# A mixture-of-experts loop with 65 steps of finer places in place of 72

## The chip, the cores and the metric

One core of a Trainium2 chip. The metric is the device time of one execution in microseconds (us), lower is better.

## The reference

Two streams (512 prompt tokens, 64 sample tokens) pass one layer of attention with three kinds of heads, and then a mixture of experts. That second half is what matters here: a router takes the 8 best of 64 small SwiGLU experts for each of the 576 tokens, and each token's result is the gated sum of its 8 experts and one shared expert:

```python
s = jax.nn.sigmoid((t @ w_router[l]).astype(jnp.float32))
_, sel = lax.top_k(s + b_router[l].astype(jnp.float32), TOP_K)
g = jnp.take_along_axis(s, sel, axis=-1)
g = g / jnp.sum(g, axis=-1, keepdims=True) * ROUTED_SCALE
...
out = (jax.nn.silu(t @ w_s_gate[l]) * (t @ w_s_up[l])) @ w_s_down[l]
...
    hid = jax.nn.silu(a) * u * gates[:, es, None]
    out = out + jnp.einsum('nef,efd->nd', hid, w_e_down[l, es])
```

There are 576 x 8 = 4608 pairs of a token and an expert. Any routing has to come out right, not only that of these inputs.

## The kernel before

The program is written engine by engine, with semaphores set by hand. The first half (projections and attention) and the router run up to about 610 us of the span. What follows is the loop over the experts.

**Units and places.** The pairs of one expert are cut into units of 32 tokens (`PART`). The program's order is fixed before the routing is known, so it consists of *places*, each of which stands for a run of units that use the same weights. There are 64 ranked places: the expert with the n-th most tokens gets the place of rank n, with `CAPACITY[n // 8]` units. What an expert has beyond them goes to *over places* (`BEYOND` units each, `N_OVER` of them), as many as the worst routing needs (`most_beyond`); an over place that no expert needs stays empty, and its units are computed on zeros and thrown away. `BLOCK` is the order of one eighth of the places, and it is repeated `N_BLOCKS` times. The order gives 288 units, and four units make one of 72 steps (`N_STEPS`).

**One step** on TensorE, in the loop that calls `gate_up`, `turn_hidden`, `turn_x` and `down`: gate-up of step i (64 matmuls, L2063: four units side by side), the turn of step i-1's hidden block (L2069), the turn of step i+1's tokens (L2045), and the down product of step i-1 (16 matmuls, L2081). ScalarE and VectorE copy and multiply in between (`x_half`, `silu`, `hidden`, `out_half`).

**Weights** of one expert are 1536 KB and lie in one of eight slots of the on-chip memory, five for ranked places and three for over places. `assign_slots` gives each place the slot of its kind that falls free first. `gate_up` waits for the loads of all places of its step. A load waits until the slot's last user's down product is done (`wait_slot_free`). Ranked loads go out on SyncE's queue in the order of places (L939), over loads are indirect transfers that GpSimd issues (`load_over`, L1181); an index beyond the experts makes a row's transfer move nothing.

**GpSimd's order** in the loop is fixed too: at step i the gather of the tokens of step i+4 (L1172, four buffers), the over loads whose slot falls free with step i-1, then the scatter of the results of step i-1 to DRAM (L1189, three buffers). Its transfers share one queue.

**VectorE's side work.** Between its copies VectorE adds the shared expert (`add_shared`), finds the gates, and builds 40 diagonal matrices of gates, one per step (`gate_of_rank`, L2590 and L2592). After the loop TensorE sums each token's eight rows with those.

**Tables.** GpSimd writes the constant tables for the routing (L1128 to L1158), two iotas for each entry of `BLOCK`, ahead of the loop.

Of the kernel before, what the change touches and what calls it, by code (L numbers as in the profile page):

```python
# [11 lines left out]
ALU = mybir.AluOpType  # L12
# [26 lines left out]
PART = 32  # L39
CAPACITY = (8, 4, 3, 3, 2, 2, 1, 1)  # L40
BEYOND, N_OVER = 2, 48


def most_beyond():


    n_all = (N_PROMPT + N_SAMPLE) * TOP_K
    level = [0] + list(range(1 + PART, N_PROMPT + N_SAMPLE + 1, PART))
    most = np.full((len(level), n_all + 1), -1000)
    most[0, 0] = 0  # L50
    for rank in reversed(range(N_EXPERTS)):
        so_far = np.maximum.accumulate(most, axis=0)
        for i, n in enumerate(level):
            over = -(-max(n - PART * CAPACITY[rank // 8], 0) // (PART * BEYOND))
            most[i] = -1000
            most[i, n:] = so_far[i, :n_all + 1 - n] + over
    return most.max()
# [3 lines left out]

BLOCK = (("rank", 0), ("rank", 4), ("over", 0), ("rank", 3), ("over", 1), ("over", 2), ("rank", 1), ("rank", 7),
         ("over", 3), ("rank", 2), ("rank", 6), ("rank", 5), ("over", 4), ("over", 5))
N_BLOCKS = 8

# [20 lines left out]

SHARED_AT, GATES_AT = 2, 16

RANK_SLOTS, OVER_SLOTS = (0, 1, 2, 3, 7), (4, 5, 6)


FIRST_FREE = {1: -5, 2: -4, 3: -3, 7: -2, 0: -1, 4: -3, 5: -2, 6: -1}
SLOT7_END = N_STEPS - 6


def assign_slots():

    free, loads, holds, slot_for = dict(FIRST_FREE), {s: 0 for s in FIRST_FREE}, {s: None for s in FIRST_FREE}, {}
    loads[0] = 1
    for i, (kind, _, first) in enumerate(PLACES):  # L100
        last = (first + PLACE_OF.count(i) - 1) // 4
        among = [s for s in (RANK_SLOTS if kind == "rank" else OVER_SLOTS) if s != 7 or last < SLOT7_END]
        s = min(among, key=lambda n: free[n])
        slot_for[i] = (s, loads[s], holds[s])
        free[s], loads[s], holds[s] = last, loads[s] + 1, i
    return slot_for, holds


SLOT_FOR, SLOT_LAST = assign_slots()

END_ORDER = (4, 0, 1, 2, 3)
# [202 lines left out]
def build(nc, io):  # L314

    ctx = ExitStack()
    with ctx:
# [108 lines left out]
        def after(name):  # L426
            return (places[name][1] + 31) // 32 * 32
# [29 lines left out]
        assert places["diag_s"][1] <= places["sh_rows"][1]  # L457

        slot4 = at("slot4", [P, WIDE], places["h2_t"][0])
        slot5 = at("slot5", [P, WIDE], after("slot4"))  # L460
# [46 lines left out]
        lists = at("lists", [P, len(LIST_TILES), PART], after("value"))  # L507
        strict = at("strict", [P, NT], after("lists"), BF16, 2)
        ident_bf = at("ident_bf", [P, P], after("strict"), BF16, 2)
        before = at("before", [N_EXPERTS, N_EXPERTS], after("ident_bf"))  # L510
        before_bf = at("before_bf", [N_EXPERTS, N_EXPERTS], after("before"), BF16, 2)
        row_of = at("row_of", [N_EXPERTS, P], after("before_bf"))
        row_end = at("row_end", [P, 1], after("row_of"))
        key_col = at("key_col", [N_EXPERTS, 1], after("row_end"))
# [26 lines left out]
        minus_no = at("minus_no", [1, N_EXPERTS], after("by_64"), BF16, 2)  # L541
        assert places["minus_no"][1] <= places["xt"][1]
        assert max(b for _, b in places.values()) <= nc.sbuf_usable_end
        slots = [slot0, slot1, slot2, slot3, slot4, slot5, slot6, slot7]

# [54 lines left out]

        slot_in = [sem(f"slot_in{i}") for i in range(8)]
        x_got_in = [sem(f"x_got_in{i}") for i in range(4)]
# [193 lines left out]
        def wait_slot_free(eng, place):  # L796

            n, _, last = SLOT_FOR[place]
            if last is not None:
                eng.wait_ge(d_full, 2 * (last_step_of(last) + 1))  # L800
            elif n in (2, 3):
                eng.wait_ge(wo_full, 10)
            elif n in (4, 5):
                eng.wait_ge(su_full, 4)
            elif n in (0, 6):
                eng.wait_ge(sd_full, 10)
            elif n == 7:
                eng.wait_ge(wo_added, 10)
                eng.wait_ge(h2_ready, 5)

        def out_bank(i):
# [63 lines left out]
        def _(sp):  # L875
# [35 lines left out]
            for s in range(2):  # L911
                sp.dma_start(g1_bc[:, s, :], mod_rows_of(0, s)).then_inc(g1_in, 16)
            for s in range(2):
                sp.dma_start(sc2_bc[:, s, :], mod_rows_of(2, s)).then_inc(sc2_in, 16)

# [4 lines left out]
            for s in range(2):  # L920
                sp.dma_start(sh2_bc[:, s, :], mod_rows_of(1, s)).then_inc(sh2_in, 16)
            sp.dma_start(r_w[:, :, :], io["w_router"][0].rearrange("(k p) n -> p k n", p=P)).then_inc(r_in, 16)
# [62 lines left out]
        def _(pool):  # L985
# [156 lines left out]

            for c in range(CAPACITY[0]):
                made(g.memset(rank_end[:, c:c + 1], float(8 * len([n for n in CAPACITY if n > c]))))

# [984 lines left out]
        def _(dve):  # L2130
# [255 lines left out]
            dve.wait_ge(x5_in, 32)  # L2386
            dve.wait_ge(g1_in, 32)
            dve.wait_ge(sc2_in, 32)
            dve.wait_ge(sh2_in, 32)

# [183 lines left out]
            def add_shared(t):  # L2574
# [128 lines left out]
```

## Time and profile before

| what | value |
|---|---|
| median of 3 runs | 1178.49 us (1176.5 to 1181.91) |
| span of the profiled execution | 1174.5 us (no other time of it is listed) |
| TensorE busy | 1064.8 us (91%) |
| VectorE, ScalarE, GpSimd busy | 42%, 31%, 30% |
| chain that ended last: TensorE's share | 82% |
| of it gate-up (L2063), down (L2081), turn of tokens (L2045) | 22%, 11%, 5% |
| all DMA over the span | 238.83 MB, 203 GB/s |

The chain that ended last is followed back from the last instruction, at each point to what released it. Where it stays on TensorE for a stretch, the length of that stretch is TensorE's own work. A wait that the profile puts down to "issue" has no instruction of another engine behind it. The granted clock is TensorE's: 1.00 is 2.4 GHz and 0.50 is 1.2 GHz.

### The profile page before, as it was taken

The page shows a single profiled execution, that of the slowest core. Times are in us where ns is not written, and L with a number is a line of the kernel's source. Part 1 is how long each engine was busy: PE and PEld are TensorE (multiplying, and loading weights), DVE is VectorE, ACT ScalarE, POOL GpSimd, SP SyncE. Part 2 cuts the span into 40 slices and gives each one's busy share as a digit, 9 for nine tenths or more (in the row PEclk, how much of TensorE's full clock was granted, in tenths as well). Part 3 has the DMA queues.
Part 4 walks back from the last instruction along what each step waited for, and adds up shares of the span by engine and source line. Part 5 has one row for each costly group of instructions (what it writes and reads, how often), then busy time and mean ns, then how long its engine had stood idle before and what let it go on. Part 6 is the DMA issues. An engine that isn't in the chain of part 4 may idle for free.

```text
span 1174.5 us, 24457 instructions
## 1 busy us (share of the span) xinstructions
PE 1064.8 (91%) x9716; PEld 647.3 (55%) x9716; DVE 498.6 (42%) x1249; ACT 368.1 (31%) x898; POOL 358.0 (30%) x411
## 2 busy tenths in 40 slices
PE   4899998899789977799899999999999999997596
PEld 1798896566674544445455555555555555553242
DVE  5427892154116556444632744333333332221146
ACT  5434431244235467511122222222222222221111
POOL 2233423332321124230222443444343434442000
PEclk9799998899899977799889999999999999998799
DMA  9322225664235000030174898979797979785496
GB/s 362 145 75 80 85 83 192 205 218 174 65 133 193 1 1 2 1 118 36 45 300 161 284 401 267 386 262 388 264 384 265 378 271 374 263 317 177 113 402 262
DMA packets 58417, 238.83 MB, mean 203 GB/s; under 512 B 22670, under 2 KB 22750, under 8 KB 46270
## 3 DMA queue, kind: packets, MB, share of 16 engines
q1 hardware_dynamic: 27792, 181.20, 41.6%
q0 software_dynamic: 30512, 56.06, 13.5%
q8 instruction: 78, 1.28, 0.4%
q14 instruction: 35, 0.29, 0.1%
HBM read 292.05 MB, written 47.40 MB: 289 GB/s over the span
## 4 chain that ended last, share of the span: by engine, by line
PE 82%; DMA 7%; DVE 3%; ACT 3%; issue 3%; POOL 2%; SPq 0%; DVEq 0%; POOLq 0%; ACTq 0%
PE bank L2063 22%; PE bank L2081 11%; PE bank L2045 5%; PE bank L1548 5%; PE bank L1550 5%; PE bank L1549 5%; PE bank L1871 4%; PE bank L2123 3%; PE bank L1654 2%; PE bank L1576 2%; DMA ada_third<-in_w_ada 2%; PE bank L1965 2%; PE bank L2069 2%; DMA w_stage<-in_w_in 1%; PE bank L1799 1%
## 5 line engine op out<-in xcount | busy, mean ns | idle before, releaser
L2063 PE MATMUL bank<-slot,xt 128*32 128x256 f32 x4608 | 264.8, 382 | 11.7 <-issue 9.9
L2063 PEld LDWEIGHTS bank<-slot,xt 128*32 128x32 f32 x4608 | 152.7, 111 | 139.8 <-issue 56.6
L1548 PE MATMUL bank<-h_hi,w_hi 128*128 128x288 f32 x464 | 142.4, 307 | 0.0
L2081 PE MATMUL bank<-slot,hid_t 128*32 128x512 f32 x1152 | 138.5, 598 | 0.7 <-ACT hid_t L1513 0.7
L1549 PE MATMUL bank<-h_lo,w_hi 128*128 128x288 f32 x464 | 139.0, 300 | 0.0
L1550 PE MATMUL bank<-h_hi,w_lo 128*128 128x288 f32 x464 | 138.8, 299 | 0.0
L1507 ACT ACTIVATE sg<-bank 128x128 f32<-128x128 f32 x72 | 20.0, 278 | 279.7 <-PE bank L2063 279.7
L2566 DVE TENSOR_TENSOR hid<-sg,bank 128x128 f32<-128x128 f32 x72 | 20.7, 288 | 187.9 <-ACT sg L1507 179.7
L777 POOL TENSOR_TENSOR w_lo<-w_stage,w_hi 128x1024 fp32r<-128x1024 f32 x28 | 67.1, 2395 | 106.8 <-ACT w_hi L1244 106.7
L1548 PEld LDWEIGHTS bank<-h_hi,w_hi 128*128 128x128 f32 x464 | 89.8, 194 | 12.1 <-issue 11.8
L1172 POOL DMA_INDIRECT x_got<-x_dram,idx_tok x72 | 73.4, 1019 | 63.9 <-DVE idx_tok L2543 36.8
L1189 POOL DMA_INDIRECT pair_dram<-out_rows,idx_pair x48 | 48.7, 1014 | 135.6 <-DVE out_rows L2572 123.3
L1549 PEld LDWEIGHTS bank<-h_lo,w_hi 128*128 128x128 f32 x464 | 89.8, 193 | 0.0
L1550 PEld LDWEIGHTS bank<-h_hi,w_lo 128*128 128x128 f32 x464 | 89.4, 193 | 0.0
L1181 POOL DMA_INDIRECT slot<-in_w_moe,idx_w x48 | 49.4, 1030 | 116.5 <-PE bank L2081 45.9
L2045 PE MATMUL bank<-ident,x_got 128*128 128x128 f32 x576 | 74.8, 273 | 0.0
L2560 DVE COPY xt<-bank 128x512 f32<-128x512 f32 x72 | 49.8, 692 | 43.1 <-PE bank L2045 43.0
L2045 PEld LDWEIGHTS bank<-ident,x_got 128*128 128x128 f32 x576 | 65.1, 141 | 1.2 <-issue 1.2
L2081 PEld LDWEIGHTS bank<-slot,hid_t 128*32 128x32 f32 x1152 | 30.1, 109 | 56.0 <-issue 54.9
L2572 DVE COPY out_rows<-bank 128x512 f32<-128x512 f32 x48 | 33.2, 692 | 58.8 <-PE bank L2081 55.6
L1871 PE MATMUL bank<-w_out_sb,o_t 128*128 128x512 f32 x108 | 46.8, 592 | 0.0
L1439 ACT ACTIVATE squares<-x 128x1024 f32<-128x1024 f32 (+1 forms) x10 | 10.6, 1057 | 113.7 <-DVE x L2640 57.5
(397 smaller groups left out, 1544.1 us busy)
## 6 DMA issues: line engine op xcount, KB each, us to landing
slot<-in_w_moe SPq DMA_DIRECT2D x65, 1536.0 KB, 11.6
w_stage<-in_w_ada SPq DMA_DIRECT2D x32, 512.0 KB, 5.3
pairs<-pair_dram SPq DMA_DIRECT2D x16, 1024.0 KB, 10.2
w_stage<-in_w_in SPq DMA_DIRECT2D x29, 512.0 KB, 3.7
resid<-in_w_ada SPq DMA_DIRECT2D x2, 2048.0 KB, 13.3
w_out_sb<-in_w_out SPq DMA_DIRECT2D x1, 4096.0 KB, 14.3
o_t<-in_x_t SPq DMA_DIRECT2D x4, 576.0 KB, 5.7
feat<-in_w_ada SPq DMA_DIRECT2D x1, 2048.0 KB, 17.9
```

What stands on the lines that cost most here:

```text
L777: e.tensor_tensor(w_lo[:, n % 2], staged(("w", n)), w_hi[:, n % 2].bitcast(F32), ALU.subtract)\
L1172: g.indirect_dma_start(x_got[:, i % 4, :], None, x_dram, bass.IndirectOffsetOnAxis(ap=idx_tok[:, i:i + 1], axis=0), bounds_check=NT - 1, o ...
L1181: g.indirect_dma_start(slot_of(i)[:, :], None, io["w_moe"].rearrange("e p w -> (e p) w"), bass.IndirectOffsetOnAxis(ap=idx_w[:, u:u + 1], ...
L1189: g.indirect_dma_start(pair_dram, bass.IndirectOffsetOnAxis(ap=idx_pair[:, i:i + 1], axis=0), out_rows_of[i % 3], None, bounds_check=NT * ...
L1548: mm(out, hi_w, hi_x, start=first, stop=False)
L1549: mm(out, hi_w, lo_x, start=False, stop=False)
L1550: return mm(out, lo_w, hi_x, start=False, stop=last)
L1871: ins = mm(out_bank(i)[0:n, :], o_t[:, k, c0:c0 + n], w_out_sb[:, k, 512 * c:512 * c + 512], start=(k == 0), stop=(k == KD - 1), skip_grou ...
L2045: ins = nc.tensor.transpose(bank[k // 4][:, P * (k % 4):P * (k % 4) + P], x_got[:, i % 4, P * k:P * k + P], ident[:, :])
L2063: ins = mm(bank[2 + i % 2][r, 0:2 * P], xt[:, i % 2, k, r], slot_of(place_no)[:, 2 * P * k:2 * P * (k + 1)], start=(k == 0), stop=(k == KD ...
L2081: ins = mm(bank[4 + 2 * (i % 2) + c][r, :], hid_t[:, i % 2, r], slot_of(place_no)[:, 2 * D + 512 * c:2 * D + 512 * c + 512], start=True, s ...
L2560: v.tensor_copy(xt[:, i % 2, 4:8, :], bank[1][:, :].rearrange("p (k c) -> p k c", k=4)).then_inc(xt_dve, 1)
```

## The change

An over place now takes one unit instead of two, and there are 72 of them instead of 48. Ranked places come in 16 classes of four instead of eight classes of eight. That makes 260 units and 65 steps; the order of places is another one, and `BLOCK` is a quarter of it. Two more slots serve over places, from step 8 on and not in the last steps. They take the memory of the shared expert's rows and of the diagonals, so VectorE keeps only the gate of each rank per step (from step 18), and writes the 40 diagonals late, ten in each of four steps from step 60 (`DIAG_AT`). Some constants move to other memory, and three semaphores of the modulation rows become one.

```diff
-CAPACITY = (8, 4, 3, 3, 2, 2, 1, 1)
-BEYOND, N_OVER = 2, 48
+N_BLOCKS = 4
+CAPACITY = (11, 8, 4, 4, 3, 3, 2, 2, 2, 2, 1, 1, 1, 1, 1, 1)
+BEYOND, N_OVER = 1, 72
...
-            over = -(-max(n - PART * CAPACITY[rank // 8], 0) // (PART * BEYOND))
+            over = -(-max(n - PART * CAPACITY[rank // N_BLOCKS], 0) // (PART * BEYOND))
...
-BLOCK = (("rank", 0), ("rank", 4), ("over", 0), ("rank", 3), ("over", 1), ("over", 2), ("rank", 1), ("rank", 7),
...
-N_BLOCKS = 8
+BLOCK = (("over", 15), ("over", 6), ("rank", 3), ("over", 17), ("rank", 5), ("rank", 15), ("over", 16), ("over", 3),
...
-SHARED_AT, GATES_AT = 2, 16
-
-RANK_SLOTS, OVER_SLOTS = (0, 1, 2, 3, 7), (4, 5, 6)
-
-
-FIRST_FREE = {1: -5, 2: -4, 3: -3, 7: -2, 0: -1, 4: -3, 5: -2, 6: -1}
-SLOT7_END = N_STEPS - 6
+SHARED_AT, GATES_AT = 2, 18
+
+RANK_SLOTS, OVER_SLOTS = (0, 1, 2, 3, 7), (4, 5, 6, 8, 9)
+
+
+ADDED_AT = SHARED_AT + 5
+FIRST_FREE = {1: -5, 2: -4, 3: -3, 7: -2, 0: -1, 4: -3, 5: -2, 6: -1, 8: ADDED_AT, 9: ADDED_AT}
+SLOT_END = {7: N_STEPS - 3, 8: N_STEPS - 5, 9: N_STEPS - 5}
...
-        among = [s for s in (RANK_SLOTS if kind == "rank" else OVER_SLOTS) if s != 7 or last < SLOT7_END]
+        among = [s for s in (RANK_SLOTS if kind == "rank" else OVER_SLOTS) if last < SLOT_END.get(s, N_STEPS)]
...
+DIAG_AT = max((PLACES[SLOT_LAST[s]][2]) // 4 for s in (8, 9)) + 1
+assert DIAG_AT + 4 <= N_STEPS
...
-        diag = at("diag", [P, 4, TOP_K, P], L0)
+        slot8 = at("slot8", [P, WIDE], after("x_got"))
+        slot9 = at("slot9", [P, WIDE], after("slot8"))
+        diag = at("diag", [P, 4, TOP_K, P], places["slot8"][0])
...
-        wout_in, x5_in, g1_in, sc2_in, sh2_in, g2_in, r_in = (
-            sem("wout_in"), sem("x5_in"), sem("g1_in"), sem("sc2_in"), sem("sh2_in"), sem("g2_in"), sem("r_in"))
+        wout_in, x5_in, mod_in, g2_in, r_in = sem("wout_in"), sem("x5_in"), sem("mod_in"), sem("g2_in"), sem("r_in")
...
+            elif n in (8, 9):
+                eng.wait_ge(shared_added, 2)
...
-                if SLOT_FOR[n][2] is None:
+                if SLOT_FOR[n][2] is None and FIRST_FREE[SLOT_FOR[n][0]] < 0:
                     load_over(n)
...
-                    if SLOT_FOR[n][2] is not None and last_step_of(SLOT_FOR[n][2]) == i - 1:
+                    s, _, last = SLOT_FOR[n]
+                    if i - 1 == (FIRST_FREE[s] if last is None else last_step_of(last)):
                         load_over(n)
...
-                if t == 4:
+                if t in (4, 3):
                     ins.then_inc(shared_added, 1)
-                    dve.wait_ge(shared_added, 1)
+                    dve.wait_ge(shared_added, 1 if t == 4 else 2)
...
-                v.tensor_scalar(diag_of(t, r), ident[0:n, 0:n], g, None, ALU.mult).then_inc(diag_ready, 1)
+
+            def diag_of_rank(t, r):
+                n = tokens(t)[1]
+                v.tensor_scalar(diag_of(t, r), ident[0:n, 0:n], rank_gate[0:n, t, r:r + 1], None, ALU.mult)\
+                    .then_inc(diag_ready, 1)
...
+                if i == DIAG_AT:
+                    for s in (8, 9):
+                        dve.wait_ge(d_full, 2 * (last_step_of(SLOT_LAST[s]) + 1))
+                for j in range(10 * (i - DIAG_AT), 10 * (i - DIAG_AT) + 10) if DIAG_AT <= i < DIAG_AT + 4 else ():
+                    diag_of_rank(*divmod(j, TOP_K))
```

What this does to the engines' orders is seen best at two places. The first is GpSimd's order in the middle of the loop. Before, a step has at most two over loads, and their slots (slot 4 is `slot_66` here, slots 5 and 6 `slot_67` and `slot_78`) alternate in a fixed pattern:

```order
L1172 DMA x_got<-x_dram,idx_tok 128x1024
L1181 DMA slot_66<-in_w_moe,idx_w 128x3072
L1189 DMA pair_dram<-out_rows,idx_pair 4608x1024
L1172 DMA x_got<-x_dram,idx_tok 128x1024
L1189 DMA pair_dram<-out_rows,idx_pair 4608x1024
L1172 DMA x_got<-x_dram,idx_tok 128x1024
L1181 DMA slot_67<-in_w_moe,idx_w 128x3072
L1181 DMA slot_78<-in_w_moe,idx_w 128x3072
L1189 DMA pair_dram<-squares,idx_pair 4608x1024
```

Now, behind the gathers for steps 52 and 53 (slots 4, 5, 6, 8 and 9 are `slot_68`, `slot_69`, `slot_80`, `slot_64` and `slot_65`):

```order
L1183 DMA x_got<-x_dram,idx_tok 128x1024
L1192 DMA slot_64<-in_w_moe,idx_w 128x3072
L1200 DMA pair_dram<-squares,idx_pair 4608x1024
L1183 DMA x_got<-x_dram,idx_tok 128x1024
L1192 DMA slot_68<-in_w_moe,idx_w 128x3072
L1192 DMA slot_69<-in_w_moe,idx_w 128x3072
L1192 DMA slot_65<-in_w_moe,idx_w 128x3072
L1200 DMA pair_dram<-out_rows,idx_pair 4608x1024
```

Up to three over loads now stand between a gather and the scatter behind it, and the first of these groups is for step 50, which comes three steps after the step that frees its slot.

The second place is VectorE, where the diagonals went. Before, from step 16 on, each step has a gate and its diagonal (the indices of a later part of the tokens stand behind them here):

```order
L2566 TENSOR_TENSOR hid<-sg,bank 128x128
L2560 COPY xt<-bank 128x512
L2572 COPY out_rows<-bank 128x512
L2590 SCALAR_TENSOR_TENSOR rank_hit,rank_gate<-rank_rows,gates 128x64
L2592 TENSOR_SCALAR diag<-ident,rank_gate 128x128
```

Now, at steps 60 and 61:

```order
L2576 TENSOR_TENSOR hid<-sg,bank 128x128
L2570 COPY xt<-bank 128x512
L2582 COPY squares<-bank 128x512
L2605 TENSOR_SCALAR diag<-ident,rank_gate 128x128 x10
L2576 TENSOR_TENSOR hid<-sg,bank 128x128
L2570 COPY xt<-bank 128x512
L2582 COPY out_rows<-bank 128x512
L2605 TENSOR_SCALAR diag<-ident,rank_gate 128x128 x10
```

The gates keep one instruction per step, and the diagonals stand in tens, behind the copy of the results and ahead of the next hidden block.

## Rows read from the trace of the kernel before

**Rows 1.** Page, busy tenths in 40 slices of the span, TensorE and DMA.

```profile
PE   4899998899789977799899999999999999997596
DMA  9322225664235000030174898979797979785496
```

**Rows 2.** Chain of waits, part of one step: start us, us, what.

```profile
653.27 1.85 PE bank L2081 x16
655.12 3.45 PE bank L2063 x64
```

**Rows 3.** Timeline of PE, gate-up of steps 4, 5, 69 to 71: start, us, what, idle before.

```profile
648.50 3.64 PE L2063 MATMUL bank<-slot,xt 128*32 128x256 f32 x64
654.94 3.64 PE L2063 MATMUL bank<-slot,xt 128*32 128x256 f32 x64
...
1070.91 3.64 PE L2063 MATMUL bank<-slot,xt 128*32 128x256 f32 x64
1084.95 6.46 PE L2063 MATMUL bank<-slot,xt 128*32 128x256 f32 x64 [7.41 <-issue]
1094.21 3.64 PE L2063 MATMUL bank<-slot,xt 128*32 128x256 f32 x64
```

**Rows 4.** Waits, 620 to 1100: total us, times, longest us.

```profile
PE bank L2063 <- issue: 9.9, 5, 7.4
```

**Rows 5.** Windows: us, busy of each engine, PEclk, DMA share, GB/s.

```profile
681.00:739.00 58.00, 57.28 (x809) 31.30 (x805) 24.56 (x51) 14.43 (x35) 24.20 (x24) 1.00 0.90 333
739.00:797.50 58.50, 57.46 (x797) 31.19 (x789) 18.26 (x54) 14.75 (x36) 24.18 (x24) 1.00 0.87 324
```

**Rows 6.** DMA, 741 to 760.

```profile
DMA packets 1823, 7.65 MB, mean 403 GB/s; under 512 B 875, under 2 KB 875, under 8 KB 1364
```

**Rows 7.** Lines L1181 (GpSimd's weight loads), then L939 (SyncE's), whole span.

```profile
DMA to landing us min/median/max: 2.1/7.9/13.6
DMA to landing us min/median/max: 6.5/11.6/16.2
```

**Rows 8.** Line L1181, the load at 649.5 and its landing.

```profile
L1181 POOL DMA_INDIRECT slot<-in_w_moe,idx_w x1: 1922/1922/1922, 649.5 to 649.5; - x1
DMA to landing us min/median/max: 7.7/7.7/7.7
```

**Rows 9.** Line L1181, the load at 1059.1, then that at 748.8.

```profile
DMA to landing us min/median/max: 2.1/2.1/2.1
DMA to landing us min/median/max: 11.9/11.9/11.9
```

**Rows 10.** Timeline of POOL, two loads in a row.

```profile
1039.74 0.99 POOL L1181 DMA_INDIRECT slot<-in_w_moe,idx_w  x1 [3.33 <-PE bank L2081]
1041.03 0.99 POOL L1181 DMA_INDIRECT slot<-in_w_moe,idx_w  x1 [0.30 <-issue]
```

**Rows 11.** Timeline of PE, two pauses; windows behind the second and that of rows 3.

```profile
760.59 3.66 PE L2063 MATMUL bank<-slot,xt 128*32 128x256 f32 x64 [1.04 <-issue]
346.26 1.32 PE L1779 MATMUL bank<-feat,bias 128*128 128x384 f32 x2 [2.34 <-POOL bias L1075]
346.60:350.00 3.40, 3.40 (x9) 1.94 (x8) 1.70 (x5) 1.21 (x3) 0.57 (x2) 0.50 0.99 359
1080.40:1090.70 10.30, 5.75 (x56) 3.15 (x60) 0.00 (x0) 0.00 (x0) 0.00 (x0) 0.50 0.82 309
```

**Rows 12.** Timelines of POOL (tables) and DVE (a diagonal and what follows).

```profile
508.08 0.24 POOL L1153 IOTA unit_rank<- 64x64 f32 x1
515.44 0.19 POOL L1156 IOTA unit_start<- 1x16 f32 x1
562.66 0.58 POOL L1162 MEMSET x_got<- 128x576 f32 x1 [47.02 <-PE bank L1861]
747.58 0.29 DVE L2592 TENSOR_SCALAR diag<-ident,rank_gate 128x128 f32<-128x128 f32 x1
750.47 0.29 DVE L2566 TENSOR_TENSOR hid<-sg,bank 128x128 f32<-128x128 f32 x1 [2.61 <-ACT sg L1507]
```

More of the change, by code:

```diff
@@ L60 @@
 assert most_beyond() <= N_OVER
-BLOCK = (("rank", 0), ("rank", 4), ("over", 0), ("rank", 3), ("over", 1), ("over", 2), ("rank", 1), ("rank", 7),
-         ("over", 3), ("rank", 2), ("rank", 6), ("rank", 5), ("over", 4), ("over", 5))
-N_BLOCKS = 8
+BLOCK = (("over", 15), ("over", 6), ("rank", 3), ("over", 17), ("rank", 5), ("rank", 15), ("over", 16), ("over", 3),
+         ("rank", 9), ("rank", 2), ("over", 5), ("over", 10), ("rank", 8), ("rank", 13), ("over", 7), ("rank", 1),
+         ("over", 14), ("over", 9), ("rank", 11), ("over", 13), ("rank", 4), ("over", 0), ("rank", 10), ("over", 11),
+         ("rank", 7), ("over", 8), ("over", 12), ("rank", 0), ("rank", 14), ("over", 4), ("rank", 6), ("over", 2),
+         ("over", 1), ("rank", 12))
 def units_of(kind, k):
@@ L453, in build @@
         sh_rows = at("sh_rows", [P, 5, D], L0)
-        diag = at("diag", [P, 4, TOP_K, P], L0)
+        slot8 = at("slot8", [P, WIDE], after("x_got"))
+        slot9 = at("slot9", [P, WIDE], after("slot8"))
+        diag = at("diag", [P, 4, TOP_K, P], places["slot8"][0])
         diag_s = at("diag_s", [P, TOP_K // 2, N_SAMPLE], after("diag"))
-        assert places["diag_s"][1] <= places["sh_rows"][1]
-        slot4 = at("slot4", [P, WIDE], places["h2_t"][0])
+        assert places["diag_s"][1] <= places["slot9"][1]
+        slot4 = at("slot4", [P, WIDE], after("slot9"))
         slot5 = at("slot5", [P, WIDE], after("slot4"))
@@ L507, in build @@
         lists = at("lists", [P, len(LIST_TILES), PART], after("value"))
-        strict = at("strict", [P, NT], after("lists"), BF16, 2)
-        ident_bf = at("ident_bf", [P, P], after("strict"), BF16, 2)
+        ident_bf = at("ident_bf", [P, P], after("lists"), BF16, 2)
         before = at("before", [N_EXPERTS, N_EXPERTS], after("ident_bf"))
         before_bf = at("before_bf", [N_EXPERTS, N_EXPERTS], after("before"), BF16, 2)
-        row_of = at("row_of", [N_EXPERTS, P], after("before_bf"))
-        row_end = at("row_end", [P, 1], after("row_of"))
+        row_end = at("row_end", [P, 1], after("before_bf"))
         key_col = at("key_col", [N_EXPERTS, 1], after("row_end"))
@@ L541, in build @@
         minus_no = at("minus_no", [1, N_EXPERTS], after("by_64"), BF16, 2)
-        assert places["minus_no"][1] <= places["xt"][1]
+        row_of = at("row_of", [N_EXPERTS, P], after("minus_no"))
+        strict = at("strict", [P, NT], after("row_of"), BF16, 2)
+        assert places["strict"][1] <= places["xt"][1]
         assert max(b for _, b in places.values()) <= nc.sbuf_usable_end
-        slots = [slot0, slot1, slot2, slot3, slot4, slot5, slot6, slot7]
+        slots = [slot0, slot1, slot2, slot3, slot4, slot5, slot6, slot7, slot8, slot9]
         consts = sem("consts")
@@ L599, in build @@
         shared_added = sem("shared_added")
-        slot_in = [sem(f"slot_in{i}") for i in range(8)]
+        slot_in = [sem(f"slot_in{i}") for i in range(len(slots))]
         x_got_in = [sem(f"x_got_in{i}") for i in range(4)]
@@ L911, in _ @@
             for s in range(2):
-                sp.dma_start(g1_bc[:, s, :], mod_rows_of(0, s)).then_inc(g1_in, 16)
+                sp.dma_start(g1_bc[:, s, :], mod_rows_of(0, s)).then_inc(mod_in, 16)
             for s in range(2):
-                sp.dma_start(sc2_bc[:, s, :], mod_rows_of(2, s)).then_inc(sc2_in, 16)
+                sp.dma_start(sc2_bc[:, s, :], mod_rows_of(2, s)).then_inc(mod_in, 16)
             sp.wait_ge(c_normed, 3)
@@ L920, in _ @@
             for s in range(2):
-                sp.dma_start(sh2_bc[:, s, :], mod_rows_of(1, s)).then_inc(sh2_in, 16)
+                sp.dma_start(sh2_bc[:, s, :], mod_rows_of(1, s)).then_inc(mod_in, 16)
             sp.dma_start(r_w[:, :, :], io["w_router"][0].rearrange("(k p) n -> p k n", p=P)).then_inc(r_in, 16)
@@ L1143, in _ @@
             for c in range(CAPACITY[0]):
-                made(g.memset(rank_end[:, c:c + 1], float(8 * len([n for n in CAPACITY if n > c]))))
+                made(g.memset(rank_end[:, c:c + 1], float(N_BLOCKS * len([n for n in CAPACITY if n > c]))))
             made(g.iota(more_end[:, :], pattern=[[64 * PART * BEYOND, N_MORE]], base=0, channel_multiplier=0, **iota))
@@ L2386, in _ @@
             dve.wait_ge(x5_in, 32)
-            dve.wait_ge(g1_in, 32)
-            dve.wait_ge(sc2_in, 32)
-            dve.wait_ge(sh2_in, 32)
+            dve.wait_ge(mod_in, 3 * 32)
             def stream(t):
```

## The prediction

> **What bounds the kernel now.** I read the page first: TensorE is busy 91% of the span, and from slice 23 to 36 TensorE is full, while the DMA row stands at 7 to 9 [rows 1]. That stretch is the loop over the experts' steps. The chain of waits shows what one step is: down 1.85 and gate-up 3.45 [rows 2], between them the two turns, and no other engine. The starts of gate-up on TensorE's timeline are 6.44 us apart (648.50 and 654.94 [rows 3]). So the loop costs steps times 6.44 us, plus whatever makes a gate-up wait. The list of waits has that: gate-up's matmuls were held by "issue" five times, 9.9 us in all, 7.4 of it once [rows 4]. The once is step 70 [rows 3]: its load goes into the slot of step 68 and can only be asked for when the step before it ends. "Issue" is a weight load here: no engine's instruction stands behind it.
>
> The windows show the second resource close by. One block of nine steps moves 324 GB/s at a DMA share of 0.87 [rows 5], and where loads pile up (741 to 760) they move 403 GB/s [rows 6].
>
> **What the change removes.** Seven steps: 7 x 6.44 = **-45.1 us**. The order of places has no load with less than one whole step of notice near the end, so the 7.41 us go, and with them the half clock that followed: step 71's gate-up began 9.26 us after step 70's, 2.82 more than 6.44 [rows 3]. The other four pauses, 2.5 us, I take as gone and count their successors below. Together **-57.8 us**.
>
> **What it adds: notice.** I call lead the number of whole steps between the end of a slot's last down product, which is the start of the gate-up two steps on, and the gate-up that needs the new contents. From the tables of places and slots: before, the fills ahead of the loop apart, 46 loads have lead 2, one has lead 0, none lead 1. After, one has lead 0 (an over place into the slot of step 0, needed in step 2) and 27 have lead 1: 22 over places and 5 ranked ones. A load with lead 1 has 6.44 us.
>
> What a load takes is in two rows: GpSimd's 2.1 to 13.6, median 7.9, SyncE's 6.5 to 16.2, median 11.6 [rows 7]. Which value applies depends on what stands in the queues. Most over places bring nothing: counted by the reference's router on its own inputs, 7 of 48 hold tokens before, 13 of 72 after. Even so such a load is not free. With one ranked load issued in the same moment, the load at 649.5 landed in 7.7 us [rows 8]. GpSimd had issued it 1.0 us after the slot fell free (648.50 [rows 3]), and it landed at 657.2; with lead 1, gate-up at 654.94 would have waited 2.3 us. The median of 7.9 says the same: 7.9 + 1.0 - 6.44 = 2.5. With SyncE's queue empty a load lands in 2.1 us, behind three ranked loads in 11.9 [rows 9]. A ranked load at its fastest, 6.5 [rows 7], and 1.0 of wake-up, miss 6.44 by 1.0.
>
> Now the steps with lead 1 or 0, each priced by the row that it is nearest to. A pause delays every later need as well, so steps 3, 5, 9, 10, 35 and 44, just behind another pause, get nothing.
> - Step 2, lead 0: 1.0 of wake-up and a landing between 2.1 and 7.7: 3.1 to 8.7, I take 5, somewhat nearer to the quiet row since few loads are out yet.
> - Steps 4, 6, 8, 17, 27, 43, 50, 51 and 60, one or two ranked loads just issued: 0 (quiet queue) to 6.5 (11.9 + 1.0 - 6.44); I take the load of rows 8, which stood just so, 2.3: 20.7.
> - Steps 11 and 34, a burst ahead and up to three over loads in a row on GpSimd, which spends 1.3 us on each (1039.74 and 1041.03 [rows 10]): 2.3 to 6.5, I take 5: 10.
> - Steps 38 and 54, a ranked load: 1.0 each: 2.0.
> - Loads with lead 2 in the fuller queues, and a late gather or two: as before 2.5.
>
> Sum **+40.2**. The burst prices are not rare. Sixteen and a quarter steps (one block) now carry 16 ranked and 3.25 filled over loads of 1536 KB, and 1152 token rows of 4 KB read and written: 30.3 + 9.4 = 39.7 MB in 104.7 us, 379 GB/s, 94% of the 403 that the full stretch shows [rows 6]. Before it was 324 [rows 5].
>
> **The clock.** A pause of 1.04 us in the loop [rows 11] left it whole, since the window around it shows 1.00 [rows 5]; one of 2.34 us in the attention stage and that of 7.41 us were each followed by a stretch at 0.50, which is 1.2 GHz [rows 11]. The one price that the loop shows is 2.82 us. Twelve of the pauses above are over 2 us (step 2, the nine, 11 and 34). Bounds: none loses it, 0; all do, 34. I take six, **+17**, since 2.3 lies at the edge of what these rows cover.
>
> **What costs nothing.** GpSimd's 40 further table iotas at 0.29 us from start to start (25 from 508.08 to 515.44) end at about 527 instead of 515.6, and its next work waits until 562.66 anyway [rows 12]; without that cover they would add 12 us. The 40 diagonals move from one per step to ten per step in four late steps: 10 x 0.29 = 2.9 us, in a place where VectorE idles 2.61 [rows 12]; what hangs over is 0.3 us on the hidden block, which TensorE takes a gate-up (3.45) later. The new wait ahead of them asks for a down product that VectorE's copy has already waited for. Merged semaphores on the modulation rows: the last one was awaited already. GpSimd's 24 more over loads against 14 fewer gathers and scatters: 1.3 us each, its share of a step goes from 3.5 to 4.1 of 6.44; a scatter may slip, and three output buffers cover it. After the loop nothing changes.
>
> **Sum:** -57.8 + 40.2 + 17 = -0.6 us. The rows are of an execution with a span of 1174.5; the runs' median is 1178.49, 4.0 above. I add the difference to the median: **1178 us**, no change. A measurement of this kernel tells a change from none at about 0.5%, 5.9 us.
>
> **Rivals.**
> *Faster: empty loads stay quiet.* For it: places without tokens outnumber the others 59 to 13, and 2.1 us plus 1.0 is well inside 6.44. Against it: the median load, 7.9 [rows 7], misses 6.44, and the whole loop's queues are busier than before. If half the nine and the two meet an idle queue, the loads cost 5 + 10.4 + 5 + 2 + 2.5 = 24.9 and three pauses lose the clock, 8.5: -24.4, **1154 us**.
>
> *Slower: the clock goes at each pause.* The place is gate-up behind a late load, the price 2.82 us a time, and it decides against the change from seven pauses on. If all twelve lose it and the two bursts cost 6.5 each: -57.8 + 43.2 + 34 = +19.4, **1198 us**. For it: both pauses of over 2 us in the rows lost it [rows 11]. Against it: a step stretched by the slow clock gives the next load more time. The Trainium skill (TensorE: Matmul & The Clock Gate, "HAM oscillation — how this bites in real kernels") tells of kernels that wait for a transfer at every tile and start each tile at the low clock; that would be this rival, and the half clock behind the 7.41 us agrees.
>
> *Slower: bytes.* If the queues could not hold 379 GB/s over a block, gate-up would follow the DMA. At the 333 GB/s that the fullest window of a whole block shows [rows 5], a block takes 119 us instead of 104.7, and the loop 58 us more in place of the late loads: -57.8 + 58 + some clock, 3 = +3, **1182 us**. Against it stand 403 GB/s over 19 us [rows 6]. The Trainium skill (DMA: Bandwidth & Descriptors, "Specifications") gives one core some 358 GB/s of HBM: by that figure, an estimate, a block takes 111 us and the loop 25 us more. The stretch at 403 speaks against that limit here, with one core at work.
>
> **Chances.** The forecast gets 0.32, the quiet loads 0.34, the clock at each pause 0.26, the bytes 0.08; the last falls half within 0.5% and half above. That makes faster 0.34, the same 0.36, slower 0.30. The forecast alone reaches from 1172 to 1184. Cases of both signs hold most of the chance, so for eight in ten I take in both and cut their far tails: 1156, close to the quiet loads' time, to 1196, close to the clock's.
>
> **What would show it.** Gate-up on 65 steps, still 6.44 apart where nothing is late; pauses "issue" before gate-up at steps 2, 11 and 34 first, 30 to 45 us in all instead of 9.9; stretches at half clock in a loop that now has one; DMA near 380 GB/s in its windows. I am wrong on the price if the over loads land in 2 to 5 us throughout, wrong on the clock if pauses of 2 to 3 us leave it whole, and wrong on the mechanism if TensorE waits for gathers or scatters instead of weights.

## The result, and the profile after

| | before | after |
|---|---|---|
| median (range) | 1177.49 us (1173.08 to 1181.91) | 1196.07 us (1190.09 to 1203.05) |
| span of the profiled execution | 1174.5 us | 1196.8 us |
| loop, first gate-up to last down's end | 479.3 us | 498.7 us |
| steps | 72 | 65 |
| gate-ups and turns held over 0.3 us, in the loop | 9.9 us, 5 times | 56.9 us, 16 times |
| gate-ups that ran partly at half clock | 1 | 9 |

The change made the kernel **slower by 1.6%** (ratio 1.0163, 95% interval 1.0116 to 1.0211; measured again beside the last runs 1195.25 us, 1.0102, 1.0055 to 1.0150). That 1195.25 is the median of four executions, one of which ran in a slow state; the ratio leaves it out. The forecast was 1178, no change. Steps are counted from 0 here, as in the prediction; the first and third expectations below count theirs from 1.

The page's slices, TensorE, its granted clock and DMA, against [rows 1]:

```profile
PE   3899998899789977899897877899979988999496
PEclk9899998899889977899799888999999999999799
DMA  9322326554162000120166876989897989789596
```

TensorE is no longer full in the loop (slices 21 to 38): eight of its slices show 7 or 8, and in three of those the clock shows 8. The waits of the loop, against [rows 4]: total us, times, longest.

```profile
PE bank L2075 <- issue: 34.7, 10, 6.6
PE bank L2075 <- DMA slot<-in_w_moe,idx_w: 21.3, 7, 8.9
PE bank L2057 <- DMA x_got<-x_dram,idx_tok: 2.0, 1, 2.0
```

Gate-up is now L2075. All but 2.0 us are waits for weights. What one looks like is on TensorE's timeline (start, length, what, idle before), steps 7 and 8, and 10 to 12:

```profile
683.26 3.64 PE L2075 MATMUL bank<-slot,xt 128*32 128x256 f32 x64
...
696.51 5.69 PE L2075 MATMUL bank<-slot,xt 128*32 128x256 f32 x64 [6.63 <-issue]
...
711.45 3.64 PE L2075 MATMUL bank<-slot,xt 128*32 128x256 f32 x64
727.01 5.80 PE L2075 MATMUL bank<-slot,xt 128*32 128x256 f32 x64 [8.93 <-DMA slot<-in_w_moe,idx_w]
735.71 3.66 PE L2075 MATMUL bank<-slot,xt 128*32 128x256 f32 x64
```

Step 8 waits 6.63 us, and its gate-up then takes 5.69 instead of 3.64: the granted clock, 1.00 from 685 to 689, is 0.50 (1.2 GHz) from 696.5 to 700.0, behind a wait in which TensorE ran no matmul. Undisturbed steps are 6.44 us apart, as before. The weights that step 8 waits for are those of over place 36, which holds no tokens. The timelines of SyncE and GpSimd show in what company its load was asked for:

```profile
684.39 1.83 SPq L950 DMA_DIRECT2D slot<-in_w_moe  x2
```

```profile
684.76 1.46 POOL L1192 DMA_INDIRECT slot<-in_w_moe,idx_w  x1 [2.32 <-DVE squares L2582]
686.53 1.02 POOL L1200 DMA_INDIRECT pair_dram<-squares,idx_pair  x1 [0.31 <-issue]
687.85 1.02 POOL L1183 DMA_INDIRECT x_got<-x_dram,idx_tok  x1 [0.30 <-issue]
```

Two ranked loads go out beside it. The DMA view, 687 to 689 us and then 689 to 694 us (queue, kind: packets, MB, share of 16 engines; q1 is SyncE's, q0 GpSimd's):

```profile
q1 hardware_dynamic: 59, 0.72, 93.1%
```

```profile
q1 hardware_dynamic: 164, 1.81, 98.4%
q0 software_dynamic: 164, 0.03, 3.2%
```

From 687 to 689 GpSimd's queue moves nothing, and its next packet starts at 689.7, 5 us after the issue of the load; from 689 to 694 both queues move 164 packets each. Sorted into the 16 engines by their starts and lengths, the packet records read like this on three of them (R a 12288-byte packet of a ranked load, 460 ns; s its end mark; E a 4-byte packet of GpSimd's queue, 9 ns; T a token row):

```
2T 1E  8R 1s 4E 1s  1E 1R 1E 1R 1E 1R 1E 1R 1E 1R 1E 1R 1E 1R 1E 1R 1E 1s ...
2T 1E  8R 1s 5E  1R 1E 1R 1E 1R 1E 1R 1E 1R 1E 1R 1E 1R 1E 1s ...
3T 1E  8R 1s 6E  1R 1E 1R 1E 1R 1E 1R 1E 1R 1E 1R 1E 1R 1E 1R ...
```

First some 8 packets an engine pass, which is one whole ranked load, and then the queues take turns, packet for packet: each 4-byte packet waits for one of 460 ns. So a load that brings nothing took 11.6 us, to 696.3. The Trainium skill (DMA: Bandwidth & Descriptors, "Queues, rings and completion order") has an engine drain a whole packet of some 9 to 17 descriptors from one queue before it goes to the next. That would be the 8R at the start, but not the turns of one and one behind them; the measurement decides.

### The profile page after: what moved, and what is told of

Its sections match the earlier page's. It is cut to its first block, busy times and chain, and to the rows that moved or that the text cites. A ratio compares the mean times of both kernels' runs of the same rounds, so it can differ in the third digit from the quotient of the medians.

```text
span 1196.8 us, 23155 instructions
## 1 busy us (share of the span) xinstructions
PE 1033.9 (86%) x9093; PEld 627.2 (52%) x9093; DVE 482.7 (40%) x1228; ACT 355.9 (30%) x870; POOL 375.2 (31%) x464
## 2 busy tenths in 40 slices
DMA packets 59851, 248.18 MB, mean 207 GB/s; under 512 B 23342, under 2 KB 23422, under 8 KB 46942
## 4 chain that ended last, share of the span: by engine, by line
PE 72%; DMA 13%; issue 5%; DVE 4%; ACT 3%; POOL 2%; SPq 0%; DVEq 0%; POOLq 0%; ACTq 0%
PE bank L2075 17%; PE bank L2093 9%; DMA slot<-in_w_moe,idx_w 5%; PE bank L1560 5%; PE bank L1562 4%; PE bank L1561 4%; PE bank L2057 4%; PE bank L1883 4%; PE bank L2135 3%; PE bank L1666 2%; DMA ada_third<-in_w_ada 2%; PE bank L1588 2%; PE bank L1977 2%; DMA x_got<-x_dram,idx_tok 2%; DMA w_stage<-in_w_ada 2%
## 5 line engine op out<-in xcount | busy, mean ns | idle before, releaser
L2075 PE MATMUL bank<-slot,xt 128*32 128x256 f32 x4160 | 254.4, 400 | 57.0 <-issue 34.7
L2075 PEld LDWEIGHTS bank<-slot,xt 128*32 128x32 f32 x4160 | 146.5, 115 | 181.2 <-issue 100.9
L1192 POOL DMA_INDIRECT slot<-in_w_moe,idx_w x72 | 75.8, 1052 | 176.2 <-PE bank L2093 97.2
L2093 PE MATMUL bank<-slot,hid_t 128*32 128x512 f32 x1040 | 125.0, 598 | 0.7 <-ACT hid_t L1525 0.7
L1183 POOL DMA_INDIRECT x_got<-x_dram,idx_tok x65 | 66.2, 1018 | 59.8 <-DVE idx_tok L2553 36.3
L2057 PE MATMUL bank<-ident,x_got 128*128 128x128 f32 x520 | 67.6, 273 | 2.0 <-DMA x_got<-x_dram,idx_tok 2.0
L1200 POOL DMA_INDIRECT pair_dram<-out_rows,idx_pair x44 | 44.6, 1014 | 76.8 <-DVE out_rows L2582 68.5
L2057 PEld LDWEIGHTS bank<-ident,x_got 128*128 128x128 f32 x520 | 58.8, 141 | 3.4 <-DMA x_got<-x_dram,idx_tok 2.2
L2570 DVE COPY xt<-bank 128x512 f32<-128x512 f32 x65 | 45.0, 692 | 37.7 <-PE bank L2057 37.5
L2093 PEld LDWEIGHTS bank<-slot,hid_t 128*32 128x32 f32 x1040 | 27.1, 109 | 50.6 <-issue 49.5
## 6 DMA issues: line engine op xcount, KB each, us to landing
feat<-in_w_ada SPq DMA_DIRECT2D x1, 2048.0 KB, 17.9
```

Of the source, the lines that this page charges most:

```text
L1183: g.indirect_dma_start(x_got[:, i % 4, :], None, x_dram, bass.IndirectOffsetOnAxis(ap=idx_tok[:, i:i + 1], axis=0), bounds_check=NT - 1, o ...
L1192: g.indirect_dma_start(slot_of(i)[:, :], None, io["w_moe"].rearrange("e p w -> (e p) w"), bass.IndirectOffsetOnAxis(ap=idx_w[:, u:u + 1], ...
L1200: g.indirect_dma_start(pair_dram, bass.IndirectOffsetOnAxis(ap=idx_pair[:, i:i + 1], axis=0), out_rows_of[i % 3], None, bounds_check=NT * ...
L2057: ins = nc.tensor.transpose(bank[k // 4][:, P * (k % 4):P * (k % 4) + P], x_got[:, i % 4, P * k:P * k + P], ident[:, :])
L2075: ins = mm(bank[2 + i % 2][r, 0:2 * P], xt[:, i % 2, k, r], slot_of(place_no)[:, 2 * P * k:2 * P * (k + 1)], start=(k == 0), stop=(k == KD ...
L2093: ins = mm(bank[4 + 2 * (i % 2) + c][r, :], hid_t[:, i % 2, r], slot_of(place_no)[:, 2 * D + 512 * c:2 * D + 512 * c + 512], start=True, s ...
```

## The experiments

Ratios are to the kernel before, from the same chip, with 95% intervals. "Loop" is from the start of the first gate-up to the end of the last down, in the profiled execution; "held" is what gate-ups and turns of tokens waited there, and is left open where repeated matmuls fill part of the waits.

| run | median us | ratio | loop us | held us |
|---|---|---|---|---|
| e11_after | 1195.25 | 1.0102 (1.0055 to 1.0150) | 495.4 | 55.0 |
| e1_no_empty | 1142.31 | 0.9745 (0.9710 to 0.9779) | 443.9 | 19.1 |
| e2_load_first | 1219.79 | 1.0397 (1.0354 to 1.0439) | 517.7 | 68.5 |
| e3_thirds | 1162.33 | 0.9895 (0.9849 to 0.9942) | 464.8 | 33.9 |
| e4_again | 1181.21 | 1.0071 (1.0037 to 1.0104) | 487.8 | |
| e5_order | 1180.27 | 1.0058 (1.0023 to 1.0092) | 481.9 | 43.1 |
| e6_before_thirds | 1172.03 | 0.9964 (0.9940 to 0.9987) | 476.1 | 7.7 |
| e7_order_thirds | 1156.02 | 0.9851 (0.9806 to 0.9896) | 460.0 | 29.3 |
| e8_late_gains | 1189.77 | 1.0112 (1.0072 to 1.0152) | 494.1 | 53.8 |
| e9_before_no_empty | 1172.23 | 0.9957 (0.9929 to 0.9985) | 475.9 | 7.6 |
| e10_order_thirds_again | 1154.36 | 0.9850 (0.9804 to 0.9896) | 458.1 | |

**Without the empty loads, after and before.** In `load_over`'s loop and in the counts that gate-up waits for:

```diff
+def left_out(i, last):
+    return PLACES[i][0] == "over" and PLACES[i][1] >= 13 and last is not None
...
-                    if i - 1 == (FIRST_FREE[s] if last is None else last_step_of(last)):
+                    if not left_out(n, last) and i - 1 == (FIRST_FREE[s] if last is None else last_step_of(last)):
```

> The loads of over places 13 and up are left out (they bring nothing; 13 of the 72 over places are filled), but for the first in each slot; everything else stays. In the loop of the changed kernel, gate-up matmuls were held 57 us in 16 pauses, and in ten of these the load that landed last was an empty one (3.1, 2.9, 6.6, 8.9, 3.9, 1.4, 5.1, 3.3, 3.6 and part of 3.4). Theory 1 (empty loads land late because their packets take turns with the ranked loads', on too short a notice): these pauses go, 38 us, with some 12 us of half clock behind them: 1196 - 50 = 1146, and what is left are pauses on ranked or filled loads at steps 6, 12, 23, 39, 55, 61 and 65 (counted from 1), under 16 us together. Theory 2 (the rank loads' bytes are the limit, the empty ones only happen to be last): no change over 10 us, 1186 to 1196. Theory 3 (GpSimd's own issuing is what delays gathers, scatters and loads, 59 issues of 1.05 us fewer): also near 1146, but then the filled over loads and the gathers start sooner after the slot's release and land in the same time as before.

> The kernel before, without the loads of over places 7 and up (7 of its 48 over places are filled; the first load into each slot stays). Theory 1 (an empty load costs only where its notice is shorter than its landing): its empty loads have two or three steps of notice, and only four of them held a gate-up, 0.3 to 1.0 us each (2.5 in all), so 1175 - 3 = 1172, 1168 to 1176. Theory 2 (an empty load costs by itself, in bandwidth, in the queue or on GpSimd; leaving 54 of them out of the changed kernel gave 54 us): some 38 left out give 35 us or more, under 1145.

Measured 1142 and 1172, both where theory 1 put them. The loads left out are 55 (72 before, 17 after) and 39 (48 and 9). In the changed kernel the pauses on empty loads are gone; what is left waits for filled and ranked loads and one gather, 19.1 us instead of the "under 16" expected. Waits of e1_no_empty, then of e9_before_no_empty:

```profile
PE bank L2079 <- issue: 13.2, 8, 5.2
PE bank L2079 <- DMA slot<-in_w_moe,idx_w: 5.8, 3, 2.6
```

```profile
PE bank L2067 <- issue: 7.6, 1, 7.6
```

So 54 us hang on loads that move no weights, and the same kind of load costs the kernel before 3 us, where each has two steps of notice or more. By the packet records it is not the bytes: the whole span moves 248.14 MB without these loads and 248.18 with them. The pages have another count, of what was read from HBM, with these loads and without:

```profile
HBM read 326.12 MB, written 43.73 MB: 309 GB/s over the span
HBM read 239.62 MB, written 43.73 MB: 249 GB/s over the span
```

The difference is that of 55 whole loads, so this count takes an empty load for a full one. The times speak against it: the empty load of step 2 landed in 2.1 us, in which 1536 KB would be 750 GB/s, while the fullest slice of any of these pages has 413, and no whole ranked load in the changed kernel landed in less than 6.2 us. Windows of the loop, before, after and e1_no_empty (us, busy of PE, PEld, DVE, ACT, POOL, PEclk, DMA share, GB/s):

```profile
640.00:1070.00 430.00, 427.48 (x5902) 230.44 (x5904) 154.31 (x373) 110.69 (x265) 177.70 (x174) 1.00 0.85 315
```

```profile
640.00:1110.00 470.00, 419.18 (x5534) 225.14 (x5534) 141.66 (x350) 103.18 (x248) 194.73 (x189) 0.95 0.85 318
```

```profile
640.00:1000.00 360.00, 349.20 (x4818) 189.71 (x4822) 119.97 (x290) 89.21 (x215) 120.29 (x119) 1.00 0.95 365
```

The loop can carry 365 GB/s with TensorE busy for 349 of 360 us. GpSimd's issuing (theory 3) is too small: of the 14 empty loads that came late in the changed kernel ten were issued 0.8 us after their slot fell free, one 1.3 us and three, second of two in a row, 2.1 us. As theory 3 said, the filled loads do go out sooner in e1_no_empty (0.8 us after their slot fell free instead of 2.1, at the median) and land no sooner after that (13.3 us at the median, 13.0 before); but 1.3 us does not make pauses of 3 to 9.

**Shorter packets, after and before.** The bytes stay, the turns get shorter:

```diff
-                    sp.dma_start(slot_of(i)[:, :], io["w_moe"].rearrange("e p w -> (e p) w")[bass.ds(row, P), :])\
-                        .then_inc(slot_in[SLOT_FOR[i][0]], 16)
+                    for c in range(0, WIDE, WIDE // 3):
+                        sp.dma_start(slot_of(i)[:, c:c + WIDE // 3],
+                                     io["w_moe"].rearrange("e p w -> (e p) w")[bass.ds(row, P), c:c + WIDE // 3])\
+                            .then_inc(slot_in[SLOT_FOR[i][0]], 16)
```

> Each ranked load is asked for as three transfers of 4096 bytes a partition instead of one of 12288; the bytes are the same. Theory 1 (an empty load's packets take turns, one for one, with the packets of the ranked loads, 0.46 us each): a turn then costs 0.16 us, an empty load beside a full SyncE queue lands some 2.4 us sooner, and one behind a gather and a scatter up to 7 us sooner: pauses 57 to 25 us, 1196 - 32 - 8 of clock = about 1156. Theory 2 (bytes): 1190 to 1205, the loads of both kinds land as before. Against: three issues for one on SyncE (0.6 us each) and shorter packets make the ranked loads themselves land later by 1 to 3 us, and ranked loads with little notice (steps 6, 12, 39, 55, 61) then hold TensorE longer: up to 10 us given back.

> The kernel before, with each ranked load asked for as three transfers of 4096 bytes a partition. There the loads have two whole steps of notice or more, but one. Theory 1 (the 4096-byte transfers gave 34 us on the changed kernel by letting loads with little notice land sooner): at most the four short pauses go, 2.5 us, and part of the 7.4 us of step 70, where a single ranked load has no notice at all and nothing beside it: 1170 to 1175. If shorter transfers are simply faster: more than 10 us faster here too, under 1165.

1162 and 1172: 34 us on the changed kernel, 3 on the one before, again theory 1, with 34 us held instead of the 25 expected. Part of what the expectation had "against" came too: a ranked load, from its first issue to its last part's landing, took 11.1 us at the median in e3_thirds and 9.1 in the changed kernel. GpSimd's weight loads, time to landing in the changed kernel, then in e3_thirds:

```profile
DMA to landing us min/median/max: 2.1/9.3/21.1
```

```profile
DMA to landing us min/median/max: 2.1/7.0/14.7
```

**The loads ahead of the gather on GpSimd.**

```diff
-                for n in ((4, 5) if i == 1 else (i + 4,)):
-                    if n < N_STEPS:
-                        gather(n)
                 for n in over_places:
...
+                for n in ((4, 5) if i == 1 else (i + 4,)):
+                    if n < N_STEPS:
+                        gather(n)
```

> On GpSimd each turn's over loads are issued ahead of the turn's gather instead of behind it. Theory 1a (what lies ahead of a load in GpSimd's queue counts: a gather's packets take turns with the ranked loads' 12288-byte packets first, eight turns of 0.46 us at most): over loads land up to 3.7 us sooner, the pauses on empty loads shrink by half, 57 to about 35 us: 1196 - 22 - some 6 of clock = 1168. Theory 1b (the gather was issued some 4 us before the load and is through by then): within 5 us of 1196. Against both: if gathers then come late, TensorE waits at the turn of the tokens and it is slower than 1196.

1220: both theories fall, and the line "against both" holds. The over loads landed no sooner (median 9.2 instead of 9.3), the waits for weights fell only from 54.9 to 49.0 us, and the gathers, now behind a load that waits for its slot, came late:

```profile
PE bank L2057 <- DMA x_got<-x_dram,idx_tok: 19.5, 6, 8.5
```

**The clock.** TensorE repeats matmuls of the step before in most of its pauses:

```diff
+AGAIN = {2: 5, 4: 5, 5: 6, 8: 13, 11: 18, 17: 7, 22: 5, 34: 10, 43: 6, 50: 6, 64: 9}
...
+                for k in range(AGAIN.get(i, 0)):
+                    for b, place_no in enumerate(places_of(i - 1)):
+                        r = slice(PART * b, PART * b + PART)
+                        mm(bank[2 + i % 2][r, 0:2 * P], xt[:, (i - 1) % 2, k % KD, r],
+                           slot_of(place_no)[:, 2 * P * (k % KD):2 * P * (k % KD + 1)],
+                           start=True, stop=True, skip_group_check=True)
```

> Ahead of eleven of the gate-ups that waited, TensorE repeats 5 to 18 groups of four matmuls of the step before, into the bank that the gate-up then overwrites, about as long as the pause there less 0.6 us. If the half clock is a loss of its own (17 us of the forecast; 18.6 us of slow steps measured in the changed kernel): the steps behind these pauses run at the full clock, 1196 - 15 = 1181. If the pauses are set by when the loads land, and the steps behind run slow inside time that the next load would have cost anyway: the pauses grow by what the clock gives back, and it stays within 5 us of 1196, with less half clock in the loop.

Step 8 in that run, repeated matmuls and then gate-up:

```profile
680.06 5.79 PE L2074 MATMUL bank<-slot,xt 128*32 128x256 f32 x104
...
687.05 3.66 PE L2082 MATMUL bank<-slot,xt 128*32 128x256 f32 x64 [1.20 <-DMA slot<-in_w_moe,idx_w]
```

Gate-up behind the wait takes 3.66 us, not 5.69. None of the nine slow gate-ups is slow any more, but two others are, at steps 27 and 38, which had no repeats and whose waits grew from 1.4 and 1.7 to 2.9 and 2.7 us. Some 14 us of half clock are gone, and the median is 1181, as the first theory said. The loop, however, is 8 to 11 us shorter (495.4 or 498.7 to 487.8), so 4 to 6 us came back as longer waits; the rest of the median's 15 lies outside the loop, where the kernels are alike, so that 1181 was hit is partly luck. In e10_order_thirds_again the loads set the pace almost alone: of four slow gate-ups one is left, and the loop is 2 us shorter.

> The kernel of the run e7_order_thirds, with groups of matmuls of the step before repeated ahead of the twelve gate-ups that waited there, for about the length of the wait less 0.6 us. Its slow steps held 9 us of half clock behind four waits. As in the run e4_again (15 of 18.6 us came back): 1156 - 7 = 1149. If the loads set the pace instead: within 3 of 1156.

**The end.** SyncE's last three loads wait for the step before the last (`sp.wait_ge(d_full, 2 * (N_STEPS - 1))`):

> The changed kernel, with SyncE's last three loads (1.5 MB for the end of the kernel) asked for one step before the last instead of when the slot they overwrite falls free (three steps earlier than that by the changed kernel's trace: 1092 to 1095 us). There the last gate-up waited 4.8 us for two filled over loads asked for at 1097.3 and 1098.7, which landed after 11.6 and 15.3 us. If these 1.5 MB are what they stood behind: the last pause falls by 3 to 4 us, 1196 - 4 = 1192, and the half clock in the last step (some 2 us) goes too. If it is the two filled loads themselves: 4.8 us stays, 1196; and if the end needs the gains, it is later by up to 5.

1190. The last gate-up, in the changed kernel and in this run:

```profile
1114.17 5.08 PE L2075 MATMUL bank<-slot,xt 128*32 128x256 f32 x64 [4.80 <-issue]
```

```profile
1109.08 3.66 PE L2075 MATMUL bank<-slot,xt 128*32 128x256 f32 x64 [2.21 <-issue]
```

The wait halves and the half clock in that step goes: half of the 4.8 us were these 1.5 MB. The time of the whole kernel can't tell: the ratio, 1.0112, lies inside the interval of the changed kernel measured again. Step 34's wait grew from 5.1 to 9.0 us in the same run, but it is 8.9 in e11_after too, so it varies by itself.

**Another order, and all together.** The places of `BLOCK` in another order (e5), and one with shorter packets and the late gains (e7):

> The changed kernel with another order of the same places in each of the four blocks; places, slots, loads and bytes are the same. Still 25 loads have less than two whole steps of notice (28 before), but they stand apart from the ranked loads that filled the queue ahead of them: a load issued into an idle GpSimd queue beside a ranked one had its first packet 4.4 us after the issue in the changed kernel, and then one packet per 0.5 us. Worked through the new order with these numbers, gate-up should be held 26 us instead of 57, and the half clock behind the pauses cost 9 instead of 19: 1196 - 41 = 1155. If the pauses come from the number of places, of loads or of bytes, which are what they were, and not from which load meets which: within 10 us of 1196.

> The changed kernel with three parts together: an order of places chosen, as in the run e5_order, by the measured landings, but for ranked loads of three transfers; the three transfers; and SyncE's last three loads (the gains for the end, 1.5 MB) held back to the step before the last. Held 22 us, half clock 6: 1196 - 57 - 19 + 28 = 1148, and some 4 less for the last pause: about 1144. If the two cures treat the same pauses and no others, the sum is no better than the better of the two alone (1155 to 1162).

1180 and 1156: two fifths and three quarters of the gain expected. The premise of e5's expectation was not met by the order I chose. Of its 57 empty loads in the loop, 50 still went out within 3 us behind a ranked load or 1.5 us ahead of one, and 13 of the empty ones have lead 1, so 43 us were held instead of 26. Nor was its 4.4 us to the first packet a fixed time: in the changed kernel five empty loads issued into an idle GpSimd queue beside ranked ones had their first packet 1.8 to 5.3 us after the issue. The 1156 of e7 lies where its expectation put it if the two cures treat the same pauses. The kernels e3_thirds, e7_order_thirds and e10_order_thirds_again beat both kernels, by 1.0 to 1.5% against the one before; e1_no_empty is not a version to use, since other routings fill the places that it leaves out.

> The changed kernel as it is, beside these two on one chip: 1196, ratio 1.012 to 1.021; the place, kind and length of its pauses as in the profile already read, give or take 1 us each, if they are set by the order of loads and not by chance: gate-up held 55 to 60 us, first gate-up at 618 to 628 us.

Places and kinds of the pauses came again, and 55.0 us were held, but the rest missed: the ratio, 1.0102, lies below the range expected, the first gate-up came at 631.1 us, and single lengths vary by up to 4 us instead of 1 (step 11 8.9 and then 5.1, step 34 5.1 and then 8.9, step 22 2.9 and then 0.7).

## Why the prediction was wrong

The direction of every term was right, and the sum came out 20 us too low in the loop, nearly all of it in one term. In us, from the two profiled executions:

| term | forecast | measured |
|---|---|---|
| seven steps of 6.44 | -45.1 | -45.1 |
| before's own pauses and slow step | -12.7 | -14.2 |
| late loads and gathers | +40.2 | +60.8 (56.9 of waits, 3.9 of slower starts behind them) |
| half clock behind the pauses | +17 | +17.9 |
| ahead of and behind the loop | 0 | +2.0 and +0.9 |
| sum | -0.6 | +22.3 |

**The failed step is the price of late loads**, +40.2 in the sum. The list of steps was nearly complete: 12 of its 14 steps are among the 16 pauses, the other two (6 and 51) stand directly behind one, and of the four more, step 5 had been put at nothing, behind step 4, and steps 22, 32 (a gather) and 64 were under "lead 2". By the prediction's own items, in us:

| item | forecast | measured |
|---|---|---|
| step 2, lead 0 | 5 | 3.1 |
| nine steps of lead 1 (5 counted for 6; 51 had none) | 20.7 | 26.6 |
| two bursts, steps 11 and 34 | 10 | 8.9 + 5.1 |
| two ranked loads, steps 38 and 54 | 2.0 | 1.7 + 1.8 |
| lead 2 and a gather, steps 22, 32 and 64 | 2.5 | 2.9 + 2.0 + 4.8 |
| delays around the pauses, some 0.2 us each | 0 | 3.9 |

Two prices fell short, and that of the burst at step 11, whose loads had two ranked ones beside them. The prediction took "the load of rows 8, which stood just so, 2.3" for nine steps with "one or two ranked loads just issued". That load had one ranked load asked for beside it. Four of the nine pauses hang on loads with one such neighbour (steps 4, 27, 43 and 60: 2.9, 1.4, 3.3 and 1.4 us) and come to 2.3 in the mean, as forecast. Four hang on loads with two (steps 5, 8, 17 and 50: 3.4, 6.6, 3.9 and 3.6) and come to 4.4. The other price is "as before 2.5" for loads with lead 2 in the fuller queues: 9.7. Half of step 64's share were the 1.5 MB for the end, as e8_late_gains shows; what made steps 22 and 32 late was not tried.

What both prices left out is the company. The prediction read the durations of empty loads off the kernel before, [rows 7 to 9], with a median of 7.9. There, 32 of 39 empty loads in the loop were asked for with no ranked load within 3 us before or 1.5 us after, and landed in 4.9 us (median); the other seven took 7.7, like the load of [rows 8]. In the changed order 51 of 56 have such a neighbour: 41 have one (8.7 us) and 10 have two (11.8). The tables of places and slots say why, and I could have counted it there: before, 7 of the 39 over slots fall free in the same step as a ranked slot, after 51 of the 56. The 20 empty loads with lead 1 took 9.4 us at the median; with 0.8 us of wake-up that misses 6.44 by 3.8, not by 2.3.

That empty loads beside ranked ones hold TensorE, and that the length of the ranked packets matters, is shown by the runs without empty loads and with shorter packets. That the number of neighbours sets the landing fits these counts and is not shown: an order that parts the two was not run, the five empty loads without a neighbour in the changed order took 7.8 us at the median (2.1 to 13.2), and in e5_order 8.6, 8.7 and 9.2 us stand behind none, one and two. What else was in the queues, the gathers and scatters of GpSimd and ranked loads asked for earlier, was not told apart from it.

**The clock** was right in sum, 17.9 against 17, by two errors that cancel: nine pauses lost it instead of six, at 2.0 us a time instead of 2.82. In this execution the eight longest pauses, 3.3 to 8.9 us, lost it. Below them length does not decide: a pause of 2.87 did (step 22), one of 3.13 did not (step 2):

```profile
640.92 3.66 PE L2075 MATMUL bank<-slot,xt 128*32 128x256 f32 x64 [3.13 <-issue]
...
809.27 5.35 PE L2075 MATMUL bank<-slot,xt 128*32 128x256 f32 x64 [2.87 <-issue]
```

**The rivals.** The clock at each pause gave 1198, nearly the measured time, but by another road: it wanted 34 us from the clock and 43 from late loads, and got 17.9 and 60.8. Quiet empty loads fell: one of the 56 asked for in the loop landed in 2.1 us, and 20 with lead 1 took 9.4 at the median. Bytes as the limit fell with e1_no_empty. The prediction set 403 GB/s over 19 us against the figure of the Trainium skill (DMA: Bandwidth & Descriptors, "Specifications") of some 358 GB/s; that run holds 365 GB/s over 360 us, so the measurement speaks against that limit here too.

**What costs nothing** did: no wait on VectorE's diagonals or GpSimd's tables stands in the list of waits, and the stretch behind the loop is 0.9 us longer. Of the signs that the prediction named, 30 to 45 us of pauses were 56.9, and DMA near 380 GB/s was 318 in the loop's window, since the same bytes took a longer loop.

## What to carry to other kernels

A small transfer's time can belong to its company more than to its size, as here, where a load of nothing took 2.1 us alone and 11.6 beside two ranked loads: read a duration from a row that stands beside the same neighbours as the new one will, and count how many of the new ones do. Where small transfers share the DMA engines with large ones, give them notice enough for a whole large load and a turn for each packet, or try shorter packets for the large ones. When a change trades steps for notice, price the notice at the landing times of the fuller queue.

## What was not expected

- Behind one whole ranked load, the queues took turns packet for packet, though one's packets take 9 ns and the other's 460 ns. A load of nothing beside two ranked loads took as long as one of them (11.6 us beside 8.3 and 11.8).
- All these kernels have nearly the same program ahead of the loop, and yet reach it between 618 and 631 us. Mostly it goes with the granted clock: the five profiled executions that start the loop by 620 us had 0.96 to 0.97 in the first 320 us, the four that start it after 625 had 0.93 to 0.95. Of the four between, three had 0.95; the kernel before, at 623.6, had 0.93. Why one execution gets more was not tried. The windows of e11_after (loop from 631.1) and e1_no_empty (619.0), us, PE busy, PEclk, DMA share, GB/s:

```profile
0.00:320.00 320.00, 277.23 (x1858) 0.93 0.44 151
```

```profile
0.00:320.00 320.00, 275.88 (x1889) 0.97 0.45 154
```

So for an edit inside the loop, the loop's own length leaves out a difference that the edit did not make. It varies too: 498.7 and 495.4 us for the changed kernel.
